# Masked scores with the factor folded into q, gate products spread from the first attention unit, and another order of copies between the two MLP products

### What is the reference?

```python
q = rope(q.reshape(b, s, N_HEADS, HEAD_DIM))          # 8 heads of 64, 2 KV groups
# three branches per head: compressed, selected (all causal blocks here), window of 512
sc = einsum(q, k) * HEAD_DIM ** -0.5
e = exp(where(mask, sc, -inf) - max); p = e / max(sum(e), 1e-30); o = p @ v   # per branch
o_nsa = g0 * o_cmp + g1 * o_sel + g2 * o_win
gate_a, gate_b = split(sigmoid(br_g), 2)              # br_g: 2048 columns of h @ w_in
merged = gate_a * (o_nsa @ w_br_nsa) + gate_b * (o_pool @ w_br_pool)
x = x + gt1 * rms_norm(merged @ w_out, g_post_mix)
y = square(relu(h @ w_fc1)) @ w_fc2                   # D_FF = 4096
x = x + gt2 * rms_norm(y, g_post_mlp)
```

### Which lines change?

The softmax factor and a minus sign move into q when it is rounded after rotary. The scores are then negative and scaled, the masks hold +1e30, and the minimum of a row is the bias of the exponential as it stands: the small VectorE operation behind the reduction goes away in four of five steps of a unit. Gate halves 2 to 30 are made in iterations 0 to 28 in place of 4 to 32. The loads of q from the third on are issued two gate blocks later in the sync engine's list, and the first two gate stores stand ahead of the loop. At the turn from fc1 to fc2 ScalarE makes the four copies u_2 before the rounded copy of weight operand 2, and VectorE makes the weight sums before the last four hidden sums; the fourth weight sum of chunk 0 moves behind the splits of operand 3.

```diff
@@ -25,7 +25,8 @@
 CH = 512
 FULL_RATE = 256
 N_CMP = (SEQ - CMP_BLOCK) // CMP_STRIDE + 1
-NEG = -1e30
+MASKED = 1e30
+Q_FACTOR = -HEAD_DIM ** -0.5
 assert SEQ // SEL_BLOCK <= SEL_TOPK
 
 
...
@@ -46,7 +47,7 @@
 
 
 HALVES = 2 * N_BR
-HALF_OF = dict(zip(range(UNITS + 4 - HALVES, UNITS + 1), range(2, HALVES - 1)))
+HALF_OF = {half - 2: half for half in range(2, HALVES - 1)}
 assert len(HALF_OF) == HALVES - 3
 
 
...
@@ -596,8 +597,8 @@
             if m == 2:
                 mix_store(2)
                 mix_store(3)
-            if m % 2 == 1 and m // 2 + 1 < TT and m >= 3:
-                load_q(m // 2 + 1)
+            if m % 2 == 1 and m >= 5:
+                load_q(m // 2)
 
         def merge_weights(q, b):
 
...
@@ -878,6 +879,8 @@
             pool.tensor_tensor(a_lo[:, a % 2, :], raw[:, (R_FM + a) % 2, :], full(a_hi[:, a % 2, :]),
                                ALU.subtract).then_inc(lo_done, 1)
 
+        gate_store(0)
+        gate_store(1)
         for it in range(UNITS + 1):
             half = HALF_OF.get(it)
             if it < UNITS:
...
@@ -887,9 +890,6 @@
             if it < UNITS:
                 for s in range(1, STEPS):
                     guards(it, s)
-            if it == 0:
-                gate_store(0)
-                gate_store(1)
             if half is not None:
                 gate_store(half)
             if it:
...
@@ -1010,7 +1010,8 @@
             act.wait_ge(rope_sum, i + 1)
             if i >= 4:
                 act.wait_ge(rope_out[i % 2], rope_out_count(i - 2))
-            act.activation(r_hi[:, i % 2, :], r_cos[:, i % 2, :], ACT.Copy).then_inc(rope_hi, 1)
+            act.activation(r_hi[:, i % 2, :], r_cos[:, i % 2, :], ACT.Copy, scale=Q_FACTOR if 2 <= i < 10 else 1.0) \
+                .then_inc(rope_hi, 1)
 
         def fm_evict(a, ch):
             g = 2 * a + ch
...
@@ -1116,13 +1117,13 @@
                 w = parts[0][1]
                 src = ps[:, 2 * (n % 2):2 * (n % 2) + len(parts), 0:w]
                 dst = (p_sel, p_win)[branch][:, u % 2, hh, 0:w * len(parts)].rearrange("p (a w) -> p a w", w=w)
-                act.activation(dst, src, ACT.Exp, bias=negm[:, n % 4, 0:1], scale=HEAD_DIM ** -0.5,
+                act.activation(dst, src, ACT.Exp, bias=negm[:, n % 4, 0:1], scale=-1.0,
                                accum_out=ssum[:, n % 4, 0:1]).then_inc(exp_done, 1)
             else:
                 w = cmp_width(c)
                 for hh in range(2):
                     ins = act.activation(p_cmp[:, u % 2, hh, 0:w], ps[:, 2 * (n % 2), 64 * hh:64 * hh + w],
-                                         ACT.Exp, bias=negm[:, n % 4, hh:hh + 1], scale=HEAD_DIM ** -0.5,
+                                         ACT.Exp, bias=negm[:, n % 4, hh:hh + 1], scale=-1.0,
                                          accum_out=ssum[:, n % 4, hh:hh + 1])
                 ins.then_inc(exp_done, 1)
 
...
@@ -1360,7 +1361,8 @@
                 w1_hi_part(n + RING)
             else:
                 fc2_left_hi(n + RING - ALL_FC1)
-                fc2_right_hi(n + RING - ALL_FC1)
+                if n < ALL_FC1 - 1:
+                    fc2_right_hi(n + RING - ALL_FC1)
 
         def f_square(part):
 
...
@@ -1382,6 +1384,8 @@
                     else:
                         act.wait_ge(part_made, c_count(FC1_CHUNKS - 1, 3, 1))
                     act.activation(u_2[:, t, :], ps[:, t, :], ACT.Copy).then_inc(u_copy, 1)
+            if n == 0:
+                fc2_right_hi(RING - 1)
             if n + RING < ALL_FC2:
                 fc2_left_hi(n + RING)
                 fc2_right_hi(n + RING)
...
@@ -1467,8 +1471,12 @@
 
         def rope_lo_part(i):
             dve.wait_ge(rope_hi, i - 1)
-            dve.tensor_tensor(r_lo[:, i % 2, :], r_cos[:, i % 2, :], full(r_hi[:, i % 2, :]), ALU.subtract) \
-                .then_inc(rope_lo, 1)
+            if 2 <= i < 10:
+                ins = dve.scalar_tensor_tensor(out=r_lo[:, i % 2, :], in0=r_cos[:, i % 2, :], scalar=Q_FACTOR,
+                                               in1=full(r_hi[:, i % 2, :]), op0=ALU.mult, op1=ALU.subtract)
+            else:
+                ins = dve.tensor_tensor(r_lo[:, i % 2, :], r_cos[:, i % 2, :], full(r_hi[:, i % 2, :]), ALU.subtract)
+            ins.then_inc(rope_lo, 1)
 
         def make_blocks(kv):
 
...
@@ -1596,21 +1604,18 @@
             dve.tensor_tensor(pt_lo[:, n % 3, 0:w], ps[:, 4 + n % 2, 0:w], full(pt_hi[:, n % 3, 0:w]),
                               ALU.subtract).then_inc(ptlo, 1)
 
-        def neg_max(u, s):
+        def neg_min(u, s):
             c, n = u // 4, STEPS * u + s
             dve.wait_ge(score_mm, n + 1)
-            k = 2 if s == 4 else 1
             if s < 4:
                 parts = score_parts(c, s // 2)
                 src = ps[:, 2 * (n % 2):2 * (n % 2) + len(parts), 0:parts[0][1]]
-                dve.tensor_reduce(smax[:, n % 4, 0:1], src, AX.XY, ALU.max).then_inc(max_done, 1)
+                dve.tensor_reduce(negm[:, n % 4, 0:1], src, AX.XY, ALU.min).then_inc(negm_done, 1)
             else:
                 src = ps[:, 2 * (n % 2), 0:P].rearrange("p (h n) -> p h n", h=2)[:, :, 0:cmp_width(c)]
-                dve.tensor_reduce(smax[:, n % 4, 0:2], src, AX.X, ALU.max).then_inc(max_done, 1)
-            dve.wait_ge(max_done, n + 1)
-
-            dve.tensor_scalar(negm[:, n % 4, 0:k], smax[:, n % 4, 0:k], NEG / 10, -HEAD_DIM ** -0.5, ALU.max,
-                              ALU.mult).then_inc(negm_done, 1)
+                dve.tensor_reduce(smin[:, n % 4, 0:2], src, AX.X, ALU.min).then_inc(min_done, 1)
+                dve.wait_ge(min_done, u + 1)
+                dve.tensor_scalar(negm[:, n % 4, 0:2], smin[:, n % 4, 0:2], MASKED / 10, None, ALU.min).then_inc(negm_done, 1)
 
         def normalise(u, s):
 
...
@@ -1640,7 +1645,7 @@
         for it in range(UNITS + 1):
             for i in range(SLOTS):
                 if it < UNITS and i % 2 == 0:
-                    neg_max(it, i // 2)
+                    neg_min(it, i // 2)
                 if it:
                     for b in range(n_banks(it - 1)):
                         if tp_slot(it - 1, b) == i:
...
@@ -1933,8 +1938,6 @@
                 for x in range(3):
                     w1_combine(1, x)
             if n == ALL_FC1 - 1:
-                for x in range(4):
-                    hidden_combine(FC1_CHUNKS - 1, x)
                 w2_combine(0, 0)
                 w2_combine(0, 1)
             if n + RING < ALL_FC1:
...
@@ -1952,7 +1955,8 @@
             elif j >= 2 and i < 4:
                 hidden_combine(j - 1, i)
         w2_combine(0, 2)
-        w2_combine(0, 3)
+        for x in range(4):
+            hidden_combine(FC1_CHUNKS - 1, x)
 
         def evacuate(n, t):
 
...
@@ -2038,7 +2042,7 @@
             if n + RING < ALL_FC2:
                 fc2_left_lo(n + RING)
                 fc2_right_lo(n + RING)
-            if j and i == 0:
+            if i == 0:
                 w2_combine(j, 3)
             if not last and i >= 4:
                 w2_combine(j + 1, i - 4)
```

### What did one profiled run look like?

One profiled execution on the slowest core, in us unless ns is written; L12 is line 12 of the kernel. 1 busy time (PEld: TensorE's weight loads), 2 busy tenths in 40 slices (PEclk: granted clock), 3 DMA queues, 4 the chain that ended last, 5 costly groups with the idle time before them and its releaser, 6 DMA issues.

```text
span 1496.0 us, 19659 instructions
## 1 busy us (share of the span) xinstructions
PE 1420.9 (95%) x7206; PEld 1188.5 (79%) x7206; DVE 1087.3 (73%) x1611; ACT 635.6 (42%) x1112; POOL 330.4 (22%) x429
## 2 busy tenths in 40 slices
PE   2897999899999999999999999999999799999997
PEld 2886777788788888888887878888888688888885
DVE  6668844777888888875432788877776977777778
ACT  1534423455656666653222663222223424333342
POOL 3314422332323222311210510000000030403134
PEclk9999999699999999999999999999999899999999
DMA  9388945222112111126552334544444852525225
GB/s 352 76 246 263 257 113 157 60 78 65 55 47 60 49 48 33 41 89 199 155 182 92 136 104 156 184 148 153 154 148 161 296 197 103 207 89 218 88 85 225
DMA packets 130855, 208.32 MB, mean 139 GB/s; under 512 B 19653, under 2 KB 84677, under 8 KB 127175
## 3 DMA queue, kind: packets, MB, share of 16 engines
q1 hardware_dynamic: 127178, 196.61, 40.0%
q0 software_dynamic: 3584, 10.49, 2.1%
HBM read 146.24 MB, written 54.53 MB: 134 GB/s over the span
## 4 chain that ended last, share of the span: by engine, by line
PE 80%; DVE 9%; ACT 3%; issue 3%; SPq 2%; DMA 2%; POOL 1%; DVEq 0%; POOLq 0%; ACTq 0%
PE ps L2056 17%; PE ps L2058 17%; PE ps L2057 17%; PE ps L2062 4%; PE ps L2063 4%; PE ps L2064 4%; PE ps L2251 4%; PE ps L2267 2%; PE ps L2218 2%; PE ps L2268 2%; PE ps L2219 2%; DVE acc L1540 1%; SPq L537 1%; SPq L516 1%; DVE ada_acc L1417 1%
## 5 line engine op out<-in xcount | busy, mean ns | idle before, releaser
L2056 PE MATMUL ps<-act_hi,a_hi 128*128 128x512 f32 x448 | 191.4, 427 | 1.5 <-DVE a_lo L1396 1.5
L2058 PE MATMUL ps<-act_hi,a_lo 128*128 128x512 f32 x448 | 175.5, 392 | 0.0
L2057 PE MATMUL ps<-act_lo,a_hi 128*128 128x512 f32 x448 | 175.1, 391 | 0.0
L2058 PE MATMUL ps<-wr_hi,left_lo 128*128 128x512 f32 x320 | 124.6, 389 | 0.0
L2057 PE MATMUL ps<-wr_lo,left_hi 128*128 128x512 f32 x320 | 124.6, 389 | 0.0
L2056 PE MATMUL ps<-wr_hi,left_hi 128*128 128x512 f32 x320 | 124.5, 389 | 0.0
L1320 ACT ACTIVATE left_hi<-left_st 128x2048 fp32r<-128x2048 f32 x28 | 53.7, 1917 | 151.6 <-PE ps L2058 97.1
L1596 DVE TENSOR_TENSOR pt_lo<-ps,pt_hi 128x512 fp32r<-128x512 f32 (+1 forms) x160 | 103.3, 646 | 19.1 <-ACT pt_hi L1138 17.9
L873 POOL TENSOR_SCALAR ssum<-ssum 128x1 f32<-128x1 f32 (+1 forms) x160 | 42.9, 268 | 282.7 <-ACT p_win L1119 139.5
L1240 ACT ACTIVATE w_hi<-w1s 128x1024 fp32r<-128x1024 f32 x54 | 57.0, 1057 | 112.3 <-PE ps L2058 74.8
L1723 DVE TENSOR_TENSOR w_lo<-w1s,w_hi 128x1024 fp32r<-128x1024 f32 x54 | 65.9, 1221 | 51.1 <-ACT w_hi L1240 51.0
(11 more groups left out here) (278 smaller groups left out, 3910.4 us busy)
## 6 DMA issues: line engine op xcount, KB each, us to landing
left_st<-h_dram SPq DMA_DIRECT2D x28, 1024.0 KB, 4.8
ada<-in_w_ada SPq DMA_DIRECT2D x48, 512.0 KB, 5.9
h_dram<-hid SPq DMA_DIRECT2D x48, 512.0 KB, 3.3
w1s<-in_w_fc SPq DMA_DIRECT2D x32, 512.0 KB, 4.3
w2s<-in_w_fc SPq DMA_DIRECT2D x16, 1024.0 KB, 7.4
raw<-in_w_in SPq DMA_DIRECT2D x28, 512.0 KB, 4.2
g_dram<-g_out POOLq DMA_DIRECT2D x32, 256.0 KB, 2.5
mg<-g_dram SPq DMA_DIRECT2D x16, 512.0 KB, 3.9
```

The lines of the kernel that those rows point to most:

```text
L2056: pe.matmul(dst, wh, mh, start=start, stop=False)
L2057: pe.matmul(dst, wh, ml, start=False, stop=False)
L2058: return pe.matmul(dst, wl, mh, start=False, stop=stop)
```

### What were the times without the change?

| | |
|---|---|
| median of 3 runs | 1496.57 us (1493.15 to 1501.62) |
| the profiled execution | 1497.85 us, span 1496.0 us |
| busy | TensorE 95%, VectorE 73%, ScalarE 42%, GpSimd 22% |
| mean granted TensorE clock | 0.98 |
| attention, first score exp to last value sum | 259.5 to 673.1 us |
| one 128x512 fp32r matmul, start to start at full clock | 0.227 us |
| such matmuls in a 10 us window at full clock | 46 |

### What was expected?

The prediction took TensorE to set the time nearly everywhere. It took 11 us off at the turn and 5 us in attention, 16 us in sum: 1496.6 - 16 = 1480.5 us, range 1474 to 1488.

### Faster or slower?

New time over old: 0.9893, so faster.

The changed kernel takes 1481.62 us (median of 4 runs, 1480.96 to 1481.99); the kernel before takes 1498.89 us beside it (median of 4 runs, 1493.15 to 1501.62). The ratio is 0.9893 with a 95% interval of 0.9877 to 0.9909, which is 16.0 us off (13.6 to 18.4). The profiled execution of after took 1481.94 us, its span is 1480.1 us.

What follows compares the result with a forecast made beforehand.

Steps and rivals of the forecast that it cites:

- The turn: From fc1 to fc2: TensorE's wait of about 9.5 us and some 2 us of low clock go; 11 us off.
- the hidden sums: At the turn: the later hidden sums should just finish before product 3 needs its banks; no separate size given.
- Attention: All attention units: same work placed elsewhere, late units gaining 10.5 us and early ones growing; 5 us off.
- the shorter score chain elsewhere hides behind TensorE: Attention outside the early and late units: the shorter score chain brings no gain, as TensorE covers it.
- The late units without gate matmuls: End of attention: without 5.4 us of gate matmuls VectorE becomes the bound; three units give some 2.7 us each.
- the draining iteration: End of attention: it gives about 2.5 us, within the 10.5 us together with three late units.
- The early units: Start of attention: four units grow about 1 us each, the first perhaps 2 more as ScalarE awaits gate weights.
- The way to the other side: Gate-weight wait and long first units cost some 12 us; TensorE's turn wait moves to hidden sums; about 1498 us.

### Why the prediction held in sum, and where its steps missed

The main cause of the 16.0 us is the turn from the first MLP product (fc1) to the second (fc2). There TensorE stood 9.5 us for four ScalarE copies that were ready to be made, but stood in ScalarE's list behind a rounding that waited 10.13 us for VectorE's weight sums. With the order of the turn alone the kernel took 1487.3 us against 1499.3 us (ratio 0.9929, 10.6 us off), and its trace was 11.6 to 11.9 us shorter from the turn to the end. "The fold" below means that the softmax factor and the sign sit in q, so that four of a unit's five score steps need no small VectorE operation. Point by point:

- **The turn, forecast at 11 us off: measured 11.6 to 11.9 us.** The wait of 9.5 us went and so did the low clock behind it: before, the granted clock was 0.69 and then 0.80 (it moves between 1.2 and 2.4 GHz) in the 20 us around the wait, and the second 10 us held 36 matmuls; after, each 10 us holds 46 at a granted clock of 1.00. With ScalarE's order changed alone the trace was 10.8 us shorter; with VectorE's order changed alone a wait of 4.3 us was left. The forecast also had the hidden sums, which now stand behind the weight sums, still in time for fc2's product 3. That held: no wait of TensorE is named behind the turn.
- **Attention, forecast at 5 us off: measured 2.7 us.** The sign held, the make-up did not. The forecast's own terms, 10.5 us gained in the late units and 6 us lost in the early ones, give 4.5 us. The 2.7 us are the fold, and the move of the gate matmuls brought nothing: with them put back the kernel took 1480.8 us against 1481.6 us.
- **The step "the shorter score chain elsewhere hides behind TensorE" failed.** Units 8 to 27 take 273.3 us with the fold and 276.1 us without it, whatever else is changed. I took it from 30 us late in attention (610 to 640 us) in which TensorE is busy for all 30.00 us, and carried it to every unit. In that place it held: with the fold alone units 25 to 30 take 94.4 us, as before. The 2.8 us come from units 8 to 24. In two of these TensorE's idle time was plain in the trace of before (0.24 us in unit 9, 0.57 us in unit 11). In others it was hidden: in unit 16 TensorE was busy 14.22 of 14.22 us, and the unit still shrank to 14.08 us.
- **The late units without gate matmuls were oversized.** Forecast were 2.7 us for each of three units and 2.5 us for the draining iteration, 10.5 us; measured were 1.8, 2.0 and 2.0 us and 1.3 us, 7.0 us. TensorE is no longer the bound there, but a unit takes 14.08 us with VectorE busy 12.63 us: ScalarE rounds each block of transposed weights, VectorE makes its rest and TensorE uses it, and TensorE waits 2.2 us a unit for these rests (6.7 us in three units, the fence below). The forecast had nearly put VectorE's busy time in for the length of the unit.
- **The early units: 7.1 us lost, 6 forecast, for another reason in part.** The first unit grew by 4.85 us (3 forecast), units 1 to 7 by 2.2 us. The forecast had ScalarE waiting there for gate weights still on their way from memory; ScalarE rounded them at 258.31 us without a wait. The first two iterations are instead as long as TensorE's list: 99 matmuls at full clock in the first 17.09 us, 16.52 us busy, where before 46 at a clock of 0.61 filled 9.46 of 12.24 us. The 48 gate matmuls of two iterations are 10.9 us (48 x 0.227); by subtraction 6.0 of them went into idle time and into what the low clock had cost, 4.85 came on top.
- **The way to the other side** (a new wait for the hidden sums, and 12 us lost in the first units) did not come about: the first did not occur and the second was 7.1 us, paid back by the late units.

TensorE's wait in the three late units of after, and ScalarE's rounding of the gate weights in its first:

```profile
PE ps L2255 <- DVE pt_lo L1604: 6.7, 9, 0.8
```

```profile
258.31 1.05 ACT L956 ACTIVATE a_hi<-raw 128x1024 fp32r<-128x1024 f32 x1
```

That a forecast of 16 us met a measured 16.0 us is in part luck. What the parts of the change gave in the traces is 14.3 us (11.6 at the turn, 2.7 in attention). The two traces differ by 15.9 us, and the other 1.6 us lie ahead of attention, where the same program scatters by 2.9 us (the first exponential comes at 256.6 to 259.5 us). The interval of the timed gain, 13.6 to 18.4 us, holds both. Within attention the late units given too much and the fold given nothing (2.8 us) in part made up for each other.

The Trainium skill ("Perfetto Trace Analysis", Identifying the Most-Contended Engine) says that matmul busy share is not a good measure of how close TensorE is to its limit, since its instructions are pipelined. This case's traces agree: at 14.22 of 14.22 us busy, unit 16 could still become 0.14 us shorter.

What stays open: with the turn alone the kernel took 1483.6 to 1489.3 us, with the turn and the fold 1480.7 to 1482.2 us; the medians differ by 6.5 us where the two traces differ by 2.8 us. The profiled run of the former was its fastest, and where its others lost time no trace shows. It is not the fold that steadies the time: with the fold alone the kernel took 1490.7 to 1502.2 us. The three kernels in which ScalarE's copies still stand behind the rounding spread over 8 us and more (10 runs or more of each), the five with the copies first over 1.0 to 5.7 us (4 to 6 runs of each); why is not shown. Nor do the timed runs bear out every small term of the traces: with both orders of the turn changed the kernel took 1487.3 us, with ScalarE's alone 1485.8 us.

### What carries over to other kernels?

At a change of stage, list for each engine what the bottleneck waits for first, and put those copies ahead of work that itself waits for someone else: here one swap in ScalarE's list gave 10.8 us in the trace, against 2.7 us for the fold and nothing for the moved matmuls. Moving independent matmuls between two stretches pays only what the stretch that receives them has idle beyond what the one that gives them up then leaves idle; read both ends, and for the giving end take a unit's length from its chain of waits, not from the busy time of the next engine. Do not count a small operation in a chain as hidden because TensorE shows 100%, and do not carry what one stretch shows to all units: here it was hidden in units 25 to 30 as long as their gate matmuls were there, and cost 2.8 us in units 8 to 24.

### What did the hardware show that was not expected?

**Gaps that the busy share hides.** The same place in unit 11, before (first fence) and after (second), TensorE's timeline (start, us, instruction, idle before):

```profile
377.71 0.39 PE L2057 MATMUL ps<-act_lo,a_hi 128*128 128x512 f32 x1
377.94 0.40 PE L2058 MATMUL ps<-act_hi,a_lo 128*128 128x512 f32 x1
378.38 0.38 PE L2267 MATMUL ps<-pt_hi,v_st 128*128 128x256 f32 x1
...
381.59 0.19 PE L2232 MATMUL ps<-mask_cmp,ident_b 128*128 128x32 bf16 x1
382.31 0.50 PE L2218 MATMUL ps<-k_hi,q_st 128*128 128x512 f32 x1 [0.53 <-ACT p_win L1119]
```

```profile
382.60 0.39 PE L2061 MATMUL ps<-act_lo,a_hi 128*128 128x512 f32 x1
382.83 0.40 PE L2062 MATMUL ps<-act_hi,a_lo 128*128 128x512 f32 x1
383.09 0.38 PE L2271 MATMUL ps<-pt_hi,v_st 128*128 128x256 f32 x1
...
386.30 0.19 PE L2236 MATMUL ps<-mask_cmp,ident_b 128*128 128x32 bf16 x1
386.64 0.50 PE L2222 MATMUL ps<-k_hi,q_st 128*128 128x512 f32 x1 [0.16 <-ACT p_win L1120]
```

A 128x512 matmul has 0.39 to 0.40 us in the rows, but the next starts 0.23 us behind it. Before, the value product starts 0.44 us behind the gate matmul, after, 0.26 us: 0.18 us gone, and neither row names a wait. Some 4 us on, the named wait for the exponential of the window branch shrinks from 0.53 to 0.16 us. The two make up the 0.54 us by which this unit became shorter. From these rows a wait of up to some 0.17 us (0.40 - 0.23, an estimate) leaves no idle time in the busy share; distances between starts show it. Unit 16 has only such gaps: its window and one place of it, in before (the first two fences) and in after (the last two).

```profile
434.58:448.80 14.22, 14.22 (x97) 12.46 (x97) 11.28 (x28) 8.17 (x20) 2.71 (x7) 1.00 0.07 24
```

```profile
436.81 0.23 PE L2224 MATMUL ps<-mask_diag,ident_b 128*128 128x128 bf16 x1
436.99 0.44 PE L2251 MATMUL ps<-ident,p_sel 128*128 128x128 f32 x2
```

```profile
438.46:452.54 14.08, 14.08 (x97) 12.38 (x97) 10.81 (x24) 8.20 (x21) 2.52 (x7) 1.00 0.07 24
```

```profile
440.70 0.23 PE L2228 MATMUL ps<-mask_diag,ident_b 128*128 128x128 bf16 x1
440.77 0.39 PE L2255 MATMUL ps<-ident,p_sel 128*128 128x128 f32 x2
```

The transposes start 0.18 us behind the mask matmul before and 0.07 us after, with TensorE busy throughout in both windows.

**VectorE held by GpSimd.** GpSimd's timeline of after, and VectorE's at the same time:

```profile
259.51 2.38 POOL L879 TENSOR_TENSOR a_lo<-raw,a_hi 128x1024 fp32r<-128x1024 f32 x1 [0.78 <-ACT a_hi L956]
```

```profile
259.65 2.33 DVE L1633 TENSOR_SCALAR p_sel<-p_sel,srec,gates 128x128 f32<-128x128 f32 x1
...
262.42 0.35 DVE L1633 TENSOR_SCALAR p_sel<-p_sel,srec,gates 128x128 f32<-128x128 f32 x1
```

The same operation takes 2.33 us while GpSimd subtracts and 0.35 us otherwise. The Trainium skill ("SBUF — State Buffer", SBUF: two separate sides) states that VectorE, when its operation runs in a mode that uses both of its ports, and GpSimd share a pair of ports by an exclusive lock held for a whole instruction. The rows agree, as the scaling ends within 0.1 us of GpSimd's operation. Against the usual time of the same size, such overlaps lengthen 12 scalings of attention by 12.8 us in all in before, and 14 by 18.4 us in after. No run changes this alone, so what it costs the kernel is not shown.
